# The first microseconds of a two-part transformer kernel: start-up arithmetic moved to GpSimd and ScalarE, second weight chunk split in halves, constants loaded in another order

**Profile.** How to read it: one execution, slowest core, us unless ns; L and a number is a source line. 1 busy time by engine, 2 the same in 40 slices (tenths; PEclk the granted TensorE clock), 3 DMA queues, 4 the chain that set the end, 5 groups by cost and what they waited for, 6 DMA issues and landing times.

```text
span 2583.8 us, 38137 instructions
## 1 busy us (share of the span) xinstructions
PE 2562.8 (99%) x14868; PEld 2228.0 (86%) x14868; DVE 1676.3 (65%) x1829; ACT 1396.3 (54%) x1665; POOL 61.2 (2%) x30
## 2 busy tenths in 40 slices
PE   9999999999999999999999999999999999999998
PEld 8888898888889988888888888888888888898887
DVE  7865687566665566666666766666766666665765
ACT  6644575446545664454466544545664454465544
POOL 0000000001000000000000000000000000000000
PEclk9999999999999999999999999999999999999999
DMA  7455444554555445555543555554345555543551
GB/s 275 147 211 184 177 150 177 188 194 175 204 187 179 142 151 188 186 183 191 195 157 122 188 187 187 187 193 180 119 167 188 187 179 194 191 155 115 193 193 66
DMA packets 63784, 454.36 MB, mean 176 GB/s; under 512 B 7120, under 2 KB 7376, under 8 KB 9280
## 3 DMA queue, kind: packets, MB, share of 16 engines
q1 hardware_dynamic: 62496, 449.67, 48.5%
q0 software_dynamic: 896, 3.05, 0.3%
q10 hardware_dynamic: 288, 0.15, 0.0%
HBM read 451.79 MB, written 1.05 MB: 175 GB/s over the span
## 4 chain that ended last, share of the span: by engine, by line
PE 94%; DVE 3%; ACT 2%; issue 1%; DMA 1%; SPq 0%; ACTq 0%; DVEq 0%
PE tb L505 28%; PE tb L510 15%; PE acc L289 10%; PE acc L290 10%; PE acc L291 10%; PE acc L255 2%; PE acc L257 2%; PE acc L258 2%; PE acc L505 1%; PE acc L915 1%; PE tb L324 1%; DVE w_lo L211 1%; PE acc L917 1%; PE acc L916 1%; PE acc L1015 1%; PE acc L510 1%
## 5 line engine op out<-in xcount | busy, mean ns | idle before, releaser
L211 DVE TENSOR_TENSOR w_lo<-raw,w_hi 128x2048 fp32r<-128x2048 f32 x416 | 953.8, 2295 | 294.1 <-ACT w_hi L204 293.4
L204 ACT ACTIVATE w_hi<-raw 128x2048 fp32r<-128x2048 f32 x425 | 812.4, 1913 | 313.0 <-PE acc L291 275.8
L505 PE MATMUL tb<-xT,w_hi 128*128 128x512 f32 x3168 | 792.1, 392 | 0.0
L505 PEld LDWEIGHTS tb<-xT,w_hi 128*128 128x128 f32 x3168 | 576.4, 189 | 108.4 <-DVE big L700 0.2
L510 PEld LDWEIGHTS tb<-xT,w_lo 128*128 128x128 f32 x3168 | 432.1, 190 | 31.0
L510 PE MATMUL tb<-xT,w_lo 128*128 128x256 f32 x3168 | 441.7, 282 | 0.0
L289 PE MATMUL acc<-w_hi,cat 128*128 128x512 f32 x1024 | 402.6, 393 | 0.0
L290 PE MATMUL acc<-w_hi,cat 128*128 128x512 f32 x1024 | 399.8, 390 | 0.0
L291 PE MATMUL acc<-w_lo,cat 128*128 128x512 f32 x1024 | 398.6, 389 | 0.0
L291 PEld LDWEIGHTS acc<-w_lo,cat 128*128 128x128 f32 x1024 | 192.3, 188 | 41.1
L289 PEld LDWEIGHTS acc<-w_hi,cat 128*128 128x128 f32 x1024 | 192.7, 188 | 38.8 <-DVE cat L711 2.7
(11 more groups left out here) (352 smaller groups left out, 2888.5 us busy)
## 6 DMA issues: line engine op xcount, KB each, us to landing
raw<-in_stream SPq DMA_DIRECT2D x425, 1024.0 KB, 4.8
h<-in_x SPq DMA_DIRECT2D x4, 256.0 KB, 4.9
raw<-in_stream SPq DMA_DIRECT2D x2, 512.0 KB, 6.2
xn<-in_gates POOLq DMA_DIRECT2D x2, 512.0 KB, 7.3
gain<-in_gains POOLq DMA_DIRECT2D x2, 512.0 KB, 5.3
out<-xn SPq DMA_DIRECT2D x2, 512.0 KB, 3.3
cst<-in_consts SPq DMA_DIRECT2D x1, 832.0 KB, 11.2
big<-in_pT POOLq DMA_DIRECT2D x2, 256.0 KB, 5.5
```

Of the source, the lines that this page charges most:

```text
L204: act.activation(w_hi[:, k % SPLIT, :], raw[:, k % RAW, :], ACT.Copy).then_inc(hi_done, 1)
L211: dve.tensor_tensor(w_lo[:, k % SPLIT, :], raw[:, k % RAW, :], w_hi[:, k % SPLIT, :], ALU.subtract).then_inc(lo_done, 1)
L505: return pe.matmul(bank, w_hi[:, c % SPLIT, at:at + P], xT[:, kt, :, :].rearrange("p a t -> p (a t)"), start=first, stop=last)
```

**Old kernel.**

| | before |
|---|---|
| time, median of 3 | 2586.03 us |
| profiled execution: its span in the trace | 2583.8 us |
| PE busy | 2562.8 us (99%) |
| PE weight loads busy | 2228.0 us (86%) |
| VectorE busy | 1676.3 us (65%) |
| ScalarE busy | 1396.3 us (54%) |
| GpSimd busy | 61.2 us (2%), 30 instructions |
| chain that ended last | PE 94%, DVE 3%, ACT 2%, issue 1%, DMA 1% |
| granted TensorE clock | 9 (tenths, 9 is 90% or more) in all 40 slices |
| `xn<-in_gates`, issue to landing | 7.3 us (median of 2) |
| `cst<-in_consts` (the large one), issue to landing | 11.2 us |

**Reference program.**

```python
proj = rms_norm(h, g_mix[l]) @ w_in[l]
q, k, v, xr, gr = jnp.split(proj, [A, 2 * A, 3 * A, 3 * A + R], axis=-1)
q = partial_rope(q.reshape(B, S, N_DIFF_HEADS, 2, DIFF_HEAD_DIM), positions)   # cos and sin of positions * freq
k = partial_rope(k.reshape(B, S, N_DIFF_HEADS, 2, DIFF_HEAD_DIM), positions)
dots = jnp.sum(lam_q[l].astype(jnp.float32) * lam_k[l].astype(jnp.float32), axis=-1)
lam = jnp.exp(dots[0]) - jnp.exp(dots[1]) + lam_init
o = diff_attention(q, k, v, lam)
xc = causal_depthwise_conv(xr, conv_w[l], conv_b[l])                           # 4 taps
y = rg_lru(xc, w_gate_a[l], b_gate_a[l], w_gate_x[l], b_gate_x[l], lru_lambda[l])   # uses softplus(-lru_lambda)
```

**Change tried.** In `start_dots`, `start_angles` and `start_factors` the engine is now GpSimd (`pool`); fused operations are written as two or three plain ones (the 64-wide sums as a tree of additions, absolute values as max less min). The first tap of each convolution tile is a ScalarE activation with scale and bias, in both layers. Chunk 1 is split in two halves, each usable alone. The constants' load is issued after chunk 3 instead of after chunk 1, and the all-ones table now travels with the identity. The copies of the masks come later in VectorE's list. The gates' load is issued by GpSimd after angles and dots.

```diff
-C_ROT, C_FOLD, C_TRI, C_ALL, C_STRICT, C_CAUSNEG, C_STRNEG = [P + 1 + i * P for i in range(7)]
+C_ALL, C_ROT, C_FOLD, C_TRI, C_STRICT, C_CAUSNEG, C_STRNEG = [P + 1 + i * P for i in range(7)]
...
+        def next_hi(act, j):
+            if j == 0:
+                act.wait_ge(raw_full[1], 16)
+            p = HALVES[j]
+            act.activation(w_hi[:, 1, p], raw[:, 1, p], ACT.Copy).then_inc(*(sig("next_hi", 0) if j == 0 else (hi_done, 1)))
+        def next_lo(dve, j):
+            dve.wait_ge(*(when("next_hi", 0) if j == 0 else (hi_done, 2)))
+            p = HALVES[j]
+            dve.tensor_tensor(w_lo[:, 1, p], raw[:, 1, p], w_hi[:, 1, p],
+                              ALU.subtract).then_inc(*(sig("next_lo", 0) if j == 0 else (lo_done, 1)))
...
             product(X0, after=x_ready(pe, n))
-            if l == 0:
-                pe.wait_ge(*when("const_in", 0))
-            product(X1, {8: lambda: spread(pe, n)} if l == 0 else {})
+            product(X1, {8: lambda: spread(pe, n)} if l == 0 else {}, after=second_half if l == 0 else None)
             product(G0, {2: lambda: spread(pe, n)} if l else {})
             pe.wait_ge(*when("rb", n))
             product(Q0)
+            if l == 0:
+                pe.wait_ge(*when("const_in", 0))
             product(K0, {7: lambda: rotate(Q0)})
...
+            def first_tap(t):
+                act.wait_ge(*when("a_taken", (l, X0 if t < 2 else X1)))
+                act.activation(a_xc[:, t, :], a_x[:, t, 0:SEQ], ACT.Identity, bias=par[:, L_CONVB + t:L_CONVB + t + 1],
+                               scale=par[:, L_CONV + t:L_CONV + t + 1]).then_inc(*sig("tap", (l, t)))
...
             spread_act(act, n, "mix_a")
-            split_hi(act, c, X1 + SPLIT)
             if l == 0:
+                split_hi(act, c, X1 + SPLIT)
+                act.wait_ge(*when("cols_in", 0))
+                for t in range(4):
+                    first_tap(t)
                 start_act(act)
+            else:
+                for t in range(4):
+                    first_tap(t)
+                split_hi(act, c, X1 + SPLIT)
             split_hi(act, c, G0 + SPLIT)
             raw_copy(Q0)
...
             def conv(t):
-                dve.wait_ge(*when("a_taken", (l, X0 if t < 2 else X1)))
-                for k_ in range(4):
...
+                for k_ in range(1, 4):
...
+                    dve.wait_ge(*(when("tap", (l, t)) if k_ == 1 else when("own", ("cv", l, t, k_ - 1))))
...
             conv(2)
             conv(3)
             if l == 0:
-                start_factors(dve)
+                dve.wait_ge(*when("const_in", 0))
+                dve.tensor_copy(bfc[:, 0, :], ident)
...
             for part in (p1, p2, p3):
-                own(dve.scalar_tensor_tensor(ang, turns, -part, ang, ALU.mult, ALU.add))
+                own(pool.tensor_scalar(tmp, turns, -part, None, ALU.mult))
+                own(pool.tensor_tensor(ang, ang, tmp, ALU.add))
...
-            load(1, 1)
-            sp.dma_start(cst[:, C_ROT:C_END], consts[:, C_ROT:C_END]).then_inc(*sig("const_in", 0, 16))
-            for k in range(2, RAW):
+            for k in range(1, RAW):
+                if k == 4:
+                    sp.dma_start(cst[:, C_ROT:C_END], consts[:, C_ROT:C_END]).then_inc(*sig("const_in", 0, 16))
                 load(k, k)
...
+            pool.dma_start(lru_par[:, :, :], lru_cols).then_inc(*sig("cols_in", 0, 16))
+            pool.dma_start(cut(0, 512), lam_qk.partition_broadcast(P)).then_inc(*sig("lam_in", 0, 16))
+            start_angles(pool)
+            start_dots(pool)
             for kind, l, c, n in PHASES:
                 if kind == "mix_a":
                     pool.wait_ge(*when("sumsq", (n, 1)))
                     pool.dma_start(a_bd, gates[l, :, :]).then_inc(*sig("gates_in", l, 16))
+                    if l == 0:
+                        start_factors(pool)
...
-                    split_lo(dve, 1)
+                    next_lo(dve, 0)
+                    next_lo(dve, 1)
                     factor_dve(dve, n, kind)
                     split_lo(dve, 2)
-                    start_dots(dve)
                     split_lo(dve, 3)
-                    start_angles(dve)
```

More of the change, by code:

```diff
@@ L226, in part_lo @@
                               ALU.subtract).then_inc(*(sig("part_lo", j) if j < 2 else (lo_done, 1)))
+        HALVES = [slice(0, HALF), slice(HALF, CH)]
+        def next_hi(act, j):
[8 more added lines that the diff above has]
+                              ALU.subtract).then_inc(*(sig("next_lo", 0) if j == 0 else (lo_done, 1)))
         def pool_lo(pool, k):
@@ L242, in columns_by_steps @@
                 pe.wait_ge(*when("part_lo", 0))
+            elif c == 1:
+                pe.wait_ge(*when("next_lo", 0))
             else:
@@ L1807, in out_rows, with second_half @@
                      between=between, **kw)
+            def second_half(kt):
+                if kt == KT // 2:
+                    pe.wait_ge(lo_done, 2)
             product(X0, after=x_ready(pe, n))
-            if l == 0:
-                pe.wait_ge(*when("const_in", 0))
-            product(X1, {8: lambda: spread(pe, n)} if l == 0 else {})
+            product(X1, {8: lambda: spread(pe, n)} if l == 0 else {}, after=second_half if l == 0 else None)
             product(G0, {2: lambda: spread(pe, n)} if l else {})
@@ L1993, in conv @@
             def conv(t):
-                dve.wait_ge(*when("a_taken", (l, X0 if t < 2 else X1)))
-                for k_ in range(4):
+                for k_ in range(1, 4):
                     src = a_x[:, t, k_:k_ + SEQ]
                     w = par[:, L_CONV + 4 * k_ + t:L_CONV + 4 * k_ + t + 1]
[L1998 to L2002, removed]
+                    dve.wait_ge(*(when("tap", (l, t)) if k_ == 1 else when("own", ("cv", l, t, k_ - 1))))
+                    ins = dve.scalar_tensor_tensor(a_xc[:, t, :], src, w, a_xc[:, t, :], ALU.mult, ALU.add)
                     ins.then_inc(*(sig("conv", (l, t)) if k_ == 3 else sig("own", ("cv", l, t, k_))))
@@ L2061, in mix_a_dve @@
             if l == 0:
-                start_factors(dve)
+                dve.wait_ge(*when("const_in", 0))
+                dve.tensor_copy(bfc[:, 0, :], ident)
+                dve.tensor_copy(tri_r[:, :], tri)
+                dve.tensor_copy(bfc[:, 1, :], cst[:, C_CAUSNEG:C_CAUSNEG + P])
+                dve.tensor_copy(bfc[:, 2, :], cst[:, C_STRNEG:C_STRNEG + P]).then_inc(*sig("masks", 0))
                 dve.wait_ge(*when("sines", 0))
@@ L2078, in mix_a_dve @@
             dve.scalar_tensor_tensor(a_th[:, :, :], a_r[:, :, :], 1.0, a_th[:, :, :], ALU.add, ALU.mult).then_inc(*sig("lru_m", l))
+            if l == 0:
+                dve.wait_ge(*when("factors", 0))
             weights(0)
@@ L2134, in start_act, with in_turn @@
             act.activation(ropeA[:, 0, :], cut(1536, SEQ), ACT.Sin).then_inc(*sig("sines", 0))
-        def in_turn(dve, part):
+        def in_turn(pool, part):
             steps = [0]
@@ L2141, in own @@
                 steps[0] += 1
-                ins.then_inc(*sig("own", (part, steps[0])))
-                dve.wait_ge(*when("own", (part, steps[0])))
-            return own
[L2146 to L2150, removed]
-            prod = cut(512, 256)
[L2153 to L2156, removed]
@@ L2158, in start_factors, with start_dots @@
-        def start_factors(dve):
-            own = in_turn(dve, "factors")
-            dve.wait_ge(*when("dexp", 0))
+                ins.then_inc(*sig("own_pool", (part, steps[0])))
+                pool.wait_ge(*when("own_pool", (part, steps[0])))
+            return own
+        def start_dots(pool):
+            own = in_turn(pool, "dots")
+            pool.wait_ge(*when("cols_in", 0))
+            pool.wait_ge(*when("lam_in", 0))
+            pool.wait_ge(*when("gain_T_in", 0))
+            prod = cut(512, 256)
+            own(pool.tensor_tensor(prod, cut(0, 256), cut(256, 256), ALU.mult))
+            terms, n_ = prod.rearrange("p (a d) -> p a d", a=4), HD // 2
+            while n_ > 1:
+                own(pool.tensor_tensor(terms[:, :, 0:n_], terms[:, :, 0:n_], terms[:, :, n_:2 * n_], ALU.add))
+                n_ //= 2
+            pool.tensor_tensor(dots.unsqueeze(2), terms[:, :, 0:1], terms[:, :, 1:2], ALU.add).then_inc(*sig("dots", 0))
+            lam_of = lru_par[:, :, L_LAM:L_SUB]
+            over, under = [t8.rearrange("p (l t) -> p l t", l=2) for t8 in (t8a, t8b)]
+            own(pool.tensor_scalar(over, lam_of, 0.0, None, ALU.max))
+            own(pool.tensor_scalar(under, lam_of, 0.0, None, ALU.min))
+            pool.tensor_tensor(t8a, t8a, t8b, ALU.subtract).then_inc(*sig("lam_abs", 0))
+            own(pool.tensor_tensor(gain_T[:, BRIDGE + 1, :], gain_T[:, BRIDGE + 1, :], gain_T[:, BRIDGE, :], ALU.mult))
@@ L2161, in start_factors @@
+        def start_factors(pool):
+            own = in_turn(pool, "factors")
+            pool.wait_ge(*when("dexp", 0))
             for l in range(DEPTH_A):
```

(40 more changed lines are left out.)

**Predicted.** TensorE, busy for 99% of the span, was taken to set the end. From 2586.03 us, 3.7 us for closed gaps came off and 0.4 us for a stall was added: 2582.7 us, between 2581.3 and 2586.0 us.

**Effect.** The kernel needs nearly the same time, 0.16% more.

The changed kernel takes 2589.98 us (median of 20 executions, 2589.37 to 2590.62); the kernel before took 2585.61 us in the same comparison (2585.06 to 2586.64). The ratio is 1.0016, with a 95% interval of 1.001 to 1.0022: 4.4 us slower, small but clear of the noise.

The account below looks back on a forecast made before the run.

Parts of the forecast that it names:

- Three gaps of TensorE: Between 14 and 58 us, before X1 (0.94 us), K0 (1.70 us) and the first scores (0.61 us); removing them gives 3.7 us.
- K0's subtraction: VectorE's split for K0, relieved of other work, should end near 32.6 us, before TensorE wants it at 34.3 us.
- What is won stays after 58 us: After 58 us the records show no TensorE gap in the rest of the stage, so the 3.7 us stay won.
- A GpSimd step of 128x256: Angles and dots on GpSimd: about 0.75 us per step, fifteen steps from 14 us ending near 27 us, dots near 30 us.
- a stall at the copy of Q0 or at the gates: ScalarE reaches the copy of Q0 at about 37 us, when its rotation is due; 0.4 us allowed for a stall.
- The strongest way to the other side: GpSimd steps take 1.3 us, dots and gates come 9 us later, TensorE waits 7 us or more; about 2590 us; no separate chance.
- The gates' load: Issued by GpSimd near 32 us, it lands near 39 us, two microseconds before its use.

**Why the prediction was wrong.**

The prediction was 2582.7 us, a gain of 3 us, between 2581.3 and 2586.0 us, with 0.08 for slower by over 0.2%. The kernel became 4.4 us slower, 0.17%. The main cause: the angles and dot products on GpSimd reached ScalarE at 37.2 us instead of about 30 us, because VectorE's subtractions of weight chunks, which read two inputs from SBUF, held up GpSimd's steps: three of them took 2.5 to 2.8 us instead of 0.74 to 0.85 us. ScalarE works its list in order and had the copy of Q0 behind that result, so TensorE stood for 7.09 us in the middle of the product K0. With the arithmetic back on VectorE and the rest of the change kept, the kernel took 2583.0 us.

Point by point:

- Three gaps of TensorE end on VectorE, and the change closes them for 3.7 us. Right. All three are gone in the changed kernel, 1.10, 1.86 and 0.77 us. K0's subtraction ended at 32.6 us, as forecast.
- What is won stays after 58 us. Right for the stage: the shift of 5.16 us at the first scores is 5.28 us at VectorE's last instruction. From there to its end the changed kernel took 0.9 us less than the kernel before, for a reason that is not known.
- A GpSimd step of 128x256 takes about 0.75 us, by a straight line from 4606 ns for 2048 columns and 1299 ns for 512; fifteen steps end near 27 us, the dots near 30 us. This is the step that failed. The size was right for GpSimd by itself: a tensor_tensor took 0.74 us with VectorE idle, and the angles ended at 27.85 us when VectorE filled the low parts of three chunks with zeros instead of subtracting. It was wrong beside VectorE at work. There single steps took 2.5 to 2.8 us, the angles ended at 33.77 us and the dots at 37.2 us. Moving work off VectorE was priced as if the two engines ran independently in just the stretch where VectorE is nearly always busy.
- 0.4 us are taken off for a stall at the copy of Q0 or at the gates. ScalarE's order was seen as the danger, but its size followed from the step above: 7.25 us, not 0.4 us. With the copy of Q0 placed before the wait for GpSimd, and GpSimd as slow as ever, the kernel took 2583.9 us.
- The half clock after the wait was not in the sum at all; it cost 2.04 us.
- The strongest way to the other side was steps of 1.3 us each because they are short and dependent, a wait of 7 us and about 2590 us. Its numbers came out: the fifteen steps of the angles took 19.6 us, 1.31 us each, TensorE waited 7.09 us, and the time was 2590.0 us. But the agreement is luck. The steps are not slow because they are short and dependent; most take 0.4 to 0.9 us, and some are held up by VectorE. The rival had no half clock (2.04 us) and no shorter end (0.9 us) in it either. That VectorE was busy with such instructions could be seen in its timeline before the change: the two subtractions below, a third at 35.03 us, and taps that read two tiles in SBUF from 31.7 us on.
- The gates' load lands about 39 us, in time. It left at 38.5 us instead of 32 us, but the longer wait hid that. It showed, as a wait of 1.49 us, once ScalarE copied Q0 first.

```profile
20.29 2.29 DVE L211 TENSOR_TENSOR w_lo<-raw,w_hi 128x2048 fp32r<-128x2048 f32 x1 [0.85 <-ACT w_hi L204]
...
23.57 2.29 DVE L211 TENSOR_TENSOR w_lo<-raw,w_hi 128x2048 fp32r<-128x2048 f32 x1
```

The Trainium skill has this rule in "SBUF — State Buffer", section "Who interferes with whom": a VectorE instruction with two SBUF inputs contends with a GpSimd instruction that reads SBUF. The traces agree, with 2.48 us against 0.74 us for the same step. One step of 2.32 us, which began before a VectorE memset and ended after it, is not explained by it.

**What to carry to other kernels.**

Before work moves from VectorE to GpSimd, look at what VectorE does in that stretch: if it runs long instructions with two inputs in SBUF, price a GpSimd step that begins beside one with the rest of that instruction on top, and ask which engine waits for the result in the order of its list. The wait for a slow helper's result belongs behind everything that TensorE needs soon; moving one call in ScalarE's list was worth 6.1 us here, more than the whole expected gain. And a wait of TensorE can cost more than its length, by a stretch at half clock: behind the waits of 3.65 and 7.09 us it cost 1.5 and 2.0 us here.

**What the runs showed of the hardware.**

- A GpSimd tensor_scalar of 128x256 f32 takes 0.85 to 0.91 us with one operation and 0.40 to 0.46 us with two, where VectorE doesn't hold it up; a second operation that adds 0 makes it the faster one (the same step 0.85 and 0.41 us). Why was not looked into.
- Beside two VectorE instructions with one input in SBUF and one in PSUM (L475, 1.27 us) GpSimd's steps kept 0.74 us and, with the second operation added, 0.41 us. Beside VectorE's memset of 128x2048 they kept 0.74 to 0.85 us. One exception is open: a step of 128x8 that began before such a memset took 2.32 us instead of 0.20 us.
- The hold-up goes both ways: six taps on VectorE took 3.49 to 4.02 us beside GpSimd's steps and 2.96 us with the arithmetic back on VectorE. Where they took 3.00 us beside GpSimd, two GpSimd steps of 0.4 us took 1.37 us each.
- The granted clock fell to one half around waits of TensorE of 7.09, 6.57 and 3.65 us, and not after those of 1.70, 1.49 and 1.16 us. After the one of 3.65 us TensorE first worked for 1.2 us at full clock. The Trainium skill, "TensorE: Matmul & The Clock Gate", section "What's actually happening", gives the same two levels, 1.2 and 2.4 GHz.
